# Moving the low-part subtraction of split weights from VectorE to GpSimd in a streaming encoder layer

## The edit

The 94 subtractions leave VectorE's program and enter GpSimd's, behind the same kind of calls at the same steps. They now stand after the tick at which ScalarE rounds the slab (`split_tick`), not half a tick to a tick behind it (`low_tick`, which is removed).

```diff
-def low_tick(n):
-    return max(min(load_tick(n) + SPLIT_LAG + 1.0, use_of(n)[0] - 1.5), split_tick(n))
...
         @block.gpsimd
         def _(pool):
+            at = {"split": 0}
+
+            def splits_until(t):
+                while at["split"] < len(FIRST_ORDER) and split_tick(FIRST_ORDER[at["split"]]) <= t:
+                    n = FIRST_ORDER[at["split"]]
+                    pool.wait_ge(hi_done, FIRST[n] + 1)
+                    nc.gpsimd.tensor_tensor(w_s[:, n % RING, SLAB:2 * SLAB], w_raw[:, n % RING, SLAB:2 * SLAB],
+                                            w_s[:, n % RING, 0:SLAB].bitcast(F32), ALU.subtract).then_inc(lo_done, 1)
+                    at["split"] += 1
+
...
             def ag(c):
-                for i in range(4 if c == 0 else 0):
-                    norm_rstd(0, 1, i)
+                for a in range(8):
+                    if c == 0 and a >= 4:
+                        norm_rstd(0, 1, a - 4)
+                    splits_until(TICK["ag", c, a] + 2)
...
             def kvq(c):
                 for s in range(len(kvq_events(c))):
+                    splits_until(TICK["kvq", c, s] + 2)
                     kq_gain(c, s)
                     kq_rstd(c, s)
 
             def front():
                 for t in range(FRONT):
+                    splits_until(TICK["win", -1, t] + 2)
...
             def window(c):
                 for s in range(window_slots(c)):
+                    splits_until(TICK["win", c, s] + 2)
...
                 for i in range(len(tiles(c + 1)) if 0 < c < NC - 1 else 0):
                     norm_rstd(0, c + 1, i)
+                    splits_until(TICK["out", c, min(i, 2 * nt - 1)] + 2)
                 for i in range(nt):
+                    splits_until(TICK["out", c, nt + i] + 2)
                     norm_rstd(1, c, i)
...
         @block.vector
         def _(dve):
-            at = {"split": 0}
-
-            def splits_until(t):
-                while at["split"] < len(FIRST_ORDER) and low_tick(FIRST_ORDER[at["split"]]) <= t:
-                    n = FIRST_ORDER[at["split"]]
-                    dve.wait_ge(hi_done, FIRST[n] + 1)
-                    nc.vector.tensor_tensor(w_s[:, n % RING, SLAB:2 * SLAB], w_raw[:, n % RING, SLAB:2 * SLAB],
-                                            w_s[:, n % RING, 0:SLAB].bitcast(F32), ALU.subtract).then_inc(lo_done, 1)
-                    at["split"] += 1
...
                 for m in range(CB):
-                    splits_until(TICK["ag", c, 2 * m] + 2)
                     for s in range(ns):
                         gated(c, m, s, (2 * m * ns + s) % 4)
-                    splits_until(TICK["ag", c, 2 * m + 1] + 2)
...
```

More of the change, by code:

```diff
@@ L1708, in kvq @@
                 for s in range(n + 1):
-                    splits_until(TICK["kvq", c, min(s, n - 1)] + 2)
                     if s < n:
@@ L1723, in front @@
                 for t in range(FRONT):
-                    splits_until(TICK["win", -1, t] + 2)
                     if t < ln0(0):
@@ L1858, in window @@
                 for s in range(window_slots(c)):
-                    splits_until(TICK["win", c, s] + 2)
                     e, pos = s // se, s % se
@@ L1920, in out @@
                         norm_scale(0, c + 1, i)
-                    splits_until(TICK["out", c, min(i, 2 * nt - 1)] + 2)
                     if i < nt:
@@ L1926, in out @@
                 for i in range(nt):
-                    splits_until(TICK["out", c, nt + i] + 2)
                     add(1, i)
@@ L1940, in _ @@
                 norm_lo(0, 0, i)
-            splits_until(0.0)
             dve.wait_ge(cache_hi, 1)
```

## The computation

```python
h = _rmsnorm(x, g_mix)
a, gate, q, k, v = split(h @ w_in)                  # 1024 -> 2560 columns
u = a * sigmoid(gate)
c = silu(_layernorm(causal_dwconv(u, w_dw) + b_dw)) @ w_pw   # 31 taps, 512 channels
q, k = _rmsnorm(q, g_q), _rmsnorm(k, g_k)           # per head, 8 heads of 64
o = _stick_breaking(q, k_all, v_all, q_pos, k_pos)  # 1 - sigmoid, reverse cumulative product
x = x + concat([c, o]) @ w_out
f = relu(_rmsnorm(x, g_ff) @ w_ff1)
x = x + (f * f) @ w_ff2
```

## The kernel as it stood

| | |
|---|---|
| median of 3 runs | 2862.72 us (2861.91 to 2863.06) |
| profiled execution, its own time | 2863.06 us |
| profiled execution, span | 2861.3 us |
| PE busy | 2714.7 us (95%) |
| DVE busy | 1646.3 us (58%), 2,585 instructions |
| ACT busy | 1087.9 us (38%) |
| POOL busy | 521.7 us (18%), 528 instructions |
| chain that ended last | PE 68%, DVE 9%, DMA 4%, ACT 4%, issue 3%, POOL 1% |

### Its profile

How to read it: one execution, slowest core, us unless ns; L and a number is a source line. 1 busy time by engine, 2 the same in 40 slices (tenths; PEclk the granted TensorE clock), 3 DMA queues, 4 the chain that set the end, 5 groups by cost and what they waited for, 6 DMA issues and landing times.

```text
span 2861.3 us, 37316 instructions
## 1 busy us (share of the span) xinstructions
PE 2714.7 (95%) x13872; PEld 2272.1 (79%) x13872; DVE 1646.3 (58%) x2585; ACT 1087.9 (38%) x2178; POOL 521.7 (18%) x528
## 2 busy tenths in 40 slices
PE   7778788999999999999999999999999999999999
PEld 6656677778888788778888797777788787898998
DVE  6786785757773468356765358736777742212122
ACT  4323533446562222345554113334666630221121
POOL 2322420012220022022221004102333310000000
PEclk9989899999999999999999999999999999999999
DMA  9586597777777658465554746844355457353442
GB/s 311 209 297 228 166 330 273 291 264 261 264 271 293 256 195 276 173 249 186 181 182 159 303 177 216 275 182 164 118 187 174 147 169 268 121 216 135 187 166 92
DMA packets 262048, 616.19 MB, mean 215 GB/s; under 512 B 23218, under 2 KB 159410, under 8 KB 213742
## 3 DMA queue, kind: packets, MB, share of 16 engines
q1 hardware_dynamic: 261869, 613.80, 60.0%
HBM read 444.79 MB, written 168.94 MB: 214 GB/s over the span
## 4 chain that ended last, share of the span: by engine, by line
PE 68%; DVE 9%; DMA 4%; ACT 4%; issue 3%; SPq 1%; POOL 1%; ACTq 0%; DVEq 0%
PE ps L1968 9%; PE ps L1970 8%; PE ps L1969 8%; PE ps L2223 7%; PE ps L2224 7%; PE ps L2225 7%; DVE stay L1814 4%; PE ps L2194 3%; PE ps L2171 3%; PE ps L2163 2%; PE ps L2323 2%; PE ps L2325 2%; PE ps L2324 2%; PE ps L2033 2%; PE ps L2035 2%
## 5 line engine op out<-in xcount | busy, mean ns | idle before, releaser
L1145 POOL TENSOR_TENSOR beta<-beta,stay 128x512 f32<-128x512 f32 (+3 forms) x328 | 311.7, 950 | 913.5 <-DVE stay L1814 913.4
L1968 PE MATMUL ps<-h2T_hi,w_s 128*128 128x512 f32 (+1 forms) x1280 | 464.8, 363 | 8.2 <-DMA w_s<-w_scratch 4.0
L1970 PE MATMUL ps<-h2T_hi,w_s 128*128 128x512 f32 (+1 forms) x1280 | 453.4, 354 | 0.0
L1969 PE MATMUL ps<-h2T_lo,w_s 128*128 128x512 f32 (+1 forms) x1280 | 453.3, 354 | 0.0
L1419 ACT ACTIVATE stay<-ps 128x512 f32<-128x512 f32 (+3 forms) x328 | 173.7, 529 | 424.6 <-DVE ps L1802 216.9
L1884 DVE TENSOR_TENSOR resid<-ps,resid 128x512 f32<-128x512 f32 x256 | 174.5, 687 | 247.4 <-PE ps L2225 247.0
L2223 PE MATMUL ps<-w_s,hid_hi 128*128 128x512 f32 x768 | 308.7, 402 | 0.0
L2224 PE MATMUL ps<-w_s,hid_lo 128*128 128x512 f32 x768 | 300.3, 391 | 0.0
L2225 PE MATMUL ps<-w_s,hid_hi 128*128 128x512 f32 x768 | 300.2, 391 | 0.0
L1494 ACT ACTIVATE ps<-ps 128x512 f32<-128x512 f32 (+1 forms) x160 | 81.8, 511 | 515.8 <-PE ps L1970 507.4
L1968 PEld LDWEIGHTS ps<-h2T_hi,w_s 128*128 128x128 f32 x1280 | 242.4, 189 | 40.0 <-DMA w_s<-w_scratch 4.2
(11 more groups left out here) (212 smaller groups left out, 5283.9 us busy)
## 6 DMA issues: line engine op xcount, KB each, us to landing
w_s<-w_scratch SPq DMA_DIRECT2D x282, 1024.0 KB, 7.9
w_scratch<-w_s SPq DMA_DIRECT2D x94, 1024.0 KB, 8.8
w_raw<-in_w_ff SPq DMA_DIRECT2D x64, 512.0 KB, 5.4
a_k<-k_scratch SPq DMA_DIRECT2D x80, 256.0 KB, 3.9
a_v<-v_scratch SPq DMA_DIRECT2D x80, 256.0 KB, 4.1
a_q<-q_scratch SPq DMA_DIRECT2D x64, 256.0 KB, 4.6
w_raw<-in_w_in SPq DMA_DIRECT2D x20, 512.0 KB, 7.7
mix_scratch<-ohl SPq DMA_DIRECT2D x66, 128.0 KB, 3.0
```

What stands on the lines that cost most here:

```text
L1145: nc.gpsimd.tensor_tensor(v[0:q.r, 0:n], v[0:q.r, 0:n], stay[q.z % 3][0:q.r, 1:n + 1], ALU.mult).then_inc(s_a, 1)
L1968: nc.tensor.matmul(out, w[0], x[0], start=start, stop=False)
L1969: nc.tensor.matmul(out, w[0], x[1], start=False, stop=False)
L1970: return nc.tensor.matmul(out, w[1], x[0], start=False, stop=stop)
```

## On the chip

The kernel now needs 1.6% more time.

The changed kernel took 2909.23 us (median, 2902.75 to 2911.88) against 2862.89 us, a ratio of 1.0163 (95% interval 1.0147 to 1.0178): 46 us slower. The forecast was 15 us slower.

A forecast was written before the change was run, and what follows sets the result against it. The prediction took VectorE and GpSimd as excluding each other wherever VectorE is short of time, between 15 and 892 us. It summed 12 us (first 100 us), 3 (output slabs) and 0 (feed-forward) to 15 us slower, 2878 us, range 2856 to 2900.

The forecast's parts named there:

- a slab would cost the pair about 2.2 us: Where VectorE is short of time: GpSimd and VectorE exclude each other, a slab costing about 0.95 us more.
- the input projection's slabs: First 100 us: 12 to 20 slabs in front of GpSimd's roots, 19 us at most, of which 12 counted.
- those of the output projection: 376 to 415 us: 8 output slabs stand near taps too, some 3 us slower.
- the wait that the forecast named: First 100 us: TensorE waited 14.0 us for the second chunk's low parts, behind GpSimd's roots.
- the price of the 64 feed-forward slabs: Feed-forward, TensorE busy 588 of 600 us: VectorE's relief gains little, late products and stores cost as much, 0.
- the ring of slabs: Feed-forward stages: the ring that holds the weight slabs leaves slack, part of the reason for 0 us.
- late products and stores: Feed-forward stages: a cost about as much as the little that VectorE's relief gains, so 0 together.
- The strongest rival: First 100 us: VectorE's freed queue shrinks TensorE's waits by about 12 us, 2851 us; faster by over 0.2%: 0.18.

## Afterwards

### Why it became 46 us slower, and what the forecast missed

**The main cause is the exclusion.** While GpSimd runs an instruction that reads SBUF, a VectorE instruction with two SBUF operands does not get on, and the other way round. Measured by themselves, 12 convolution taps of 128x512 on VectorE take 8.04 us and 4 subtractions of 128x1024 on GpSimd 9.23 us; started together they take 16.37 us, and a tap beside a subtraction takes 2.83 us in place of 0.74. In the kernel, VectorE gave away 115.5 us of work and was only 3.6 us less busy, since its other instructions grew by 112 us, the taps (69 us) and the attention's scans (22 us) most of all. With fills of about the same length, which read nothing, in the subtractions' place, the kernel took 2865.8 us in place of 2909.2: by the ratios the exclusion is worth 39 us of the 46.6. That kernel leaves out the weights' low parts, but this by itself gained nothing: from the second chunk's feed-forward input to the end, behind all splits, it took 1,888.3 us, and the kernel before 1,888.7.

The Trainium skill, SBUF — State Buffer, section "SBUF: two separate sides", says that VectorE and GpSimd share one pair of ports as an exclusive lock, taken by VectorE for an operation with two SBUF inputs (only against a GpSimd operation that reads SBUF), and held for the whole instruction. By that rule, the trace agrees: 16.37 us against a sum of 17.27, and fills leave the taps at 8.04 us.

**The second cause is the place in GpSimd's queue.** The subtractions stood ahead of the roots and attention products of the same step. Five times TensorE waited for a product behind three or four subtractions in a row, 17.1 us in all. Spread out and placed behind them, the same subtractions cost 27.5 us in place of 46.6, so the place is worth 19 us. With the fills it is worth 17. The longest row, seven subtractions (19.4 us) at the start of the feed-forward stage, had no product right behind it and stayed together in the kernel with the spread; its cost came through VectorE.

**Against these stands the relief of VectorE.** With subtractions of one column, and so nearly nothing on GpSimd, the kernel took 2842.0 us, 18 us less than before. Relief of 18 us, about 8 us of length that neither cause names, 17 us of place and 39 us of exclusion give -18 + 8 + 17 + 39 = +46 us. In the two profiles, whose spans lie 47.4 us apart, TensorE was idle for 38.9 us more and busy for 8.5 us more with the same matmuls, at a mean granted clock of 0.975 in place of 0.983.

**Point by point.** The forecast said that the two engines exclude each other, and that a slab would cost the pair about 2.2 us in place of 1.26. That mechanism held: a slab took 2.31 us alone and 2.6 us in the kernel, and the kernel became slower.

It put 12 us on the input projection's slabs, and 3 us on those of the output projection. The sum came close: with these 30 slabs (the two of the pointwise projection among them) on GpSimd and the rest on VectorE the kernel was 11 us slower (7 to 15). In part that was luck. The two groups were not measured apart, and the wait that the forecast named, TensorE's 14.0 us for the second chunk's low parts, grew only to 15.5 us; it also lay at 92 to 124 us and not in the first 100. What grew was the wait for the packed q and k, from 9.4 to 20.3 us, and one of 6.5 us for the gated values was new.

The step that failed is the price of the 64 feed-forward slabs, put at 0 because TensorE was busy 588 of 600 us there and the ring of slabs leaves slack. They cost about 36 us: the difference between the kernel with 30 slabs on GpSimd and the one with all 94. The slack of the slabs was real, as TensorE never waited for a low part of a weight. But the subtraction delayed other work on the two engines that has less slack: from 495 to 515 us eight taps took 19.8 us beside seven subtractions, and the low part of the hidden units queued behind them, for which TensorE then waited 5.8 us; and GpSimd's attention products came late, another 17.1 us. Neither wait is there with 30 slabs on GpSimd. Behind the 5.8 us the granted clock was 0.50 from 515 to 520 us, so a wait cost more than its length: between these two kernels TensorE's idle time grew by 27.9 us and its busy time by 12.6. VectorE's busy time did not show this loss, as the 64 slabs made it 14.7 us shorter (1657.4 to 1642.7 us). A TensorE that is nearly always busy had no wait to shrink, but it could get new ones; the forecast read the share only in the first sense. It did name late products and stores, but set them against the relief without a number; the products alone cost 17.1 us of waits.

The strongest rival said that VectorE's relief would win 12 us, early in the kernel. The relief is real: with subtractions of one column the last low part of the second chunk starts at 122.9 us in place of 134.6, 11.7 us earlier, and the whole kernel gains 18 us. But it is there only where GpSimd hardly reads SBUF. With real subtractions that low part starts at 141.2 us, and over the span the lengthening of 112 us takes the relief back.

### What to carry to other kernels

Work moved from VectorE to GpSimd escaped the exclusion only where it read no SBUF or where VectorE took an operand from PSUM meanwhile, and even then it held up GpSimd's queue. Otherwise price it as time in which both are held, and look at VectorE's busy time afterwards: if it does not fall by what was taken off, the lengthened instructions show the exclusion. Price a moved instruction by what stands behind it in its new queue and beside it on the other engine, not only by whether its own result has slack. If it has to move, place it behind the short instructions that others wait for, and in small groups. A TensorE that is busy 98% of a stage has no wait to lose, but it can get new ones.

### What the runs showed of the hardware

- Exclusion goes by turns. Beside the four subtractions the first five taps took 11.19 us and the other seven 4.71 us: the first tap was not held, and the next four took 2.8 us each, one for each subtraction. In the kernel before, GpSimd's root of one column did not get such turns: it took 8.36 us at 70.19 us, beside eight taps, a scaling and a subtraction with two SBUF operands each, and 0.55 us at 67.13 us; why is open.
- A copy of 128x1024 on GpSimd (1.00 us) excludes the taps like a subtraction (2.31 us): 11.16 us together. Fills (0.91 us) do not.
- VectorE's operation with a single SBUF operand was slow beside GpSimd's subtractions too, 13.65 us for 12: four of them took 2.56 us each, the shortest 534 ns. The Trainium skill, SBUF — State Buffer, section "SBUF: two separate sides", counts VectorE's operations in a 2-port mode among those that take the shared pair; by that rule, the 13.65 us agree if the operation ran in such a mode, which no run here shows.
- TensorE's granted clock was 0.50 from 515 to 520 us, behind an idle time of 5.8 us, and 0.98 from 520 to 525 us.
